# A mixture-of-experts tail on one core: TensorE's tiles in loops, scores in four PSUM banks, ScalarE's tile in another order, two scatters a tile

**Profile.** How to read it: one execution, slowest core, us unless ns; L and a number is a source line. 1 busy time by engine, 2 the same in 40 slices (tenths; PEclk the granted TensorE clock), 3 DMA queues, 4 the chain that set the end, 5 groups by cost and what they waited for, 6 DMA issues and landing times.

```text
span 2719.9 us, 33721 instructions
## 1 busy us (share of the span) xinstructions
PE 2402.3 (88%) x10438; PEld 1892.9 (70%) x10438; DVE 2054.5 (76%) x3817; ACT 1145.4 (42%) x2430; POOL 1004.4 (37%) x665
## 2 busy tenths in 40 slices
PE   4987888999899787979998989888789999999996
PEld 3767766566456566767776877776667778777775
DVE  4877714666478864888888888867579989888898
ACT  2232033444311143227676667776333333333333
POOL 2013104422022320774866867678222222222221
PEclk8988998999999988989999989999899999999998
DMA  7546754432032325658989989899999999999996
GB/s 277 214 158 249 275 220 137 141 124 94 31 131 102 136 78 177 148 145 272 314 274 316 301 278 301 273 305 324 349 367 389 385 392 393 393 391 380 393 395 249
DMA packets 276215, 698.50 MB, mean 257 GB/s; under 512 B 52833, under 2 KB 164833, under 8 KB 234849
## 3 DMA queue, kind: packets, MB, share of 16 engines
q1 hardware_dynamic: 182624, 384.03, 39.7%
q0 software_dynamic: 74496, 270.70, 28.9%
q10 hardware_dynamic: 18944, 41.95, 4.3%
HBM read 614.67 MB, written 81.92 MB: 256 GB/s over the span
## 4 chain that ended last, share of the span: by engine, by line
PE 46%; DVE 18%; DMA 15%; issue 6%; DVEq 6%; POOL 4%; ACT 3%; ACTq 2%; SPq 1%; PEldq 0%; PEld 0%; POOLq 0%
PE ps L899 24%; DMA raw<-in_table 10%; PE ps L590 7%; PE ps L575 4%; DVE arena L1482 3%; DVEq L1846 2%; POOL gate_scratch L2046 2%; PE ps L602 2%; DMA arena<-in_weights 2%; DVE t_lo L1851 2%; PE ps L939 2%; ACTq L1333 1%; DMA rows<-in_rows,pick_e 1%; DVE g_acc L1834 1%; DVE rows L1825 1%
## 5 line engine op out<-in xcount | busy, mean ns | idle before, releaser
L2035 POOL DMA_INDIRECT rows<-in_rows,pick_e x256 | 307.4, 1201 | 737.2 <-DVE g_acc L1834 678.1
L1261 ACT CAST t_hi<-raw 128x1024 fp32r<-128x1024 f32 x256 | 268.9, 1050 | 624.5 <-PE ps L899 517.1
L2046 POOL DMA_INDIRECT gate_scratch<-cell_g,cell x256 | 457.2, 1786 | 158.1 <-DVE cell_g L1820 82.2
L899 PE MATMUL ps<-n_hi,t_hi 128*128 128x512 f32 x1024 | 416.7, 407 | 32.2 <-ACT gate_in L1266 19.1
L899 PE MATMUL ps<-t_hi,c_hi 128*128 128x512 f32 x1024 | 403.5, 394 | 45.6 <-DVE c_lo L1775 45.6
L1970 POOL TENSOR_TENSOR w_lo<-ring,w_hi 128x1024 fp32r<-128x1024 f32 x76 | 191.0, 2520 | 665.7 <-ACT w_hi L1014 558.7
L899 PE MATMUL ps<-n_lo,t_hi 128*128 128x512 f32 x1024 | 408.0, 398 | 0.0
L899 PE MATMUL ps<-n_hi,t_lo 128*128 128x512 f32 x1024 | 407.1, 398 | 0.0
L899 PE MATMUL ps<-t_lo,c_hi 128*128 128x512 f32 x1024 | 400.7, 391 | 0.0
L899 PE MATMUL ps<-t_hi,c_lo 128*128 128x512 f32 x1024 | 400.5, 391 | 0.0
L1834 DVE SCALAR_TENSOR_TENSOR g_acc<-rows,small,g_acc 128x1024 f32<-128x1024 f32 x254 | 326.3, 1285 | 98.1 <-ACT small L1334 81.5
(11 more groups left out here) (206 smaller groups left out, 3793.7 us busy)
## 6 DMA issues: line engine op xcount, KB each, us to landing
raw<-in_table SPq DMA_DIRECT2D x256, 512.0 KB, 9.9
ring<-in_weights SPq DMA_DIRECT2D x44, 2048.0 KB, 8.6
act_scratch<-gate_in SPq DMA_DIRECT2D x128, 256.0 KB, 4.4
act_in<-act_scratch SPq DMA_DIRECT2D x128, 256.0 KB, 10.0
gate_in<-gate_scratch SPq DMA_DIRECT2D x32, 1024.0 KB, 14.0
arena<-in_weights ACTq DMA_DIRECT2D x24, 1024.0 KB, 9.4
gate_scratch<-score_in SPq DMA_DIRECT2D x16, 1024.0 KB, 12.6
gate_scratch<-staged ACTq DMA_DIRECT2D x8, 2048.0 KB, 10.3
```

The lines of the kernel that those rows point to most:

```text
L899: last = mm(out, a, b_, start=start and x == 0, stop=stop and x == len(pairs) - 1, skip_group_check=True)
L1261: copy(t_hi[:, K % 3, :], raw[:, K % 4, :]).then_inc(hi_ready, 1)
L2035: G.indirect_dma_start(rows[:, j % 4, :], None, rows_in, bass.IndirectOffsetOnAxis(ap=pick_e[:, j:j + 1], axis=0)).then_inc(row_in[j % 4], 16)
L2046: G.indirect_dma_start(gate_cells, bass.IndirectOffsetOnAxis(ap=cell[:, n:n + 1], axis=0), cell_g[:, n:n + 1], None, compute_op=ALU.add).t ...
```

**Old kernel.**

| | us |
|---|---|
| three runs | 2717.22, 2724.94, 2725.82 (median 2724.94) |
| the profiled execution, its own time | 2721.77 |
| its span, first to last instruction | 2719.9 |
| TensorE busy in it | 2402.3 (88%) |
| VectorE busy | 2054.5 (76%) |
| ScalarE busy | 1145.4 (42%) |
| GpSimd busy | 1004.4 (37%) |

**Task.**

```python
def chunk(xc):                                     # 128 tokens
    q = (xc @ w_q).reshape(TOKEN_CHUNK, PEER_HEADS, 2, PEER_HALF)
    s = jnp.einsum('thpd,hpnd->thpn', q, keys)
    top_s, top_i = lax.top_k(s, PEER_TOPK)          # 16 of 128, twice
    cand = top_s[:, :, 0, :, None] + top_s[:, :, 1, None, :]
    best_s, best_j = lax.top_k(cand.reshape(..., 256), PEER_TOPK)
    ...
    expert = i1 * PEER_KEYS + i2                    # one of 16384
    g = jax.nn.softmax(best_s, axis=-1)
    act = gelu(einsum('thkd,td->thk', u_tab[expert], xc)) * g
    return einsum('thk,thkd->td', act, v_tab[expert])
x = x + gt2 * peer;   y = rmsnorm(x, g_final)
```

**Patch.** Six edits. `score` writes to bank 6, 7, 0 or 1 by `k % 4`, and waits for the gelu of tile k-4 where it waited for that of k-2. TensorE's program, before a straight line of 256 tiles, has loops: five rounds of 12 score tiles (28 to 87, with six gate steps each), two rounds of 12 (98 to 121, with twelve gate steps each), and twenty rounds of six combine tiles (4 to 123); the numbers waited for are computed in registers there. ScalarE's tile begins with `gelu(k - 1)`; `exp_pair` and `exp_block` come after `gathered`, and `exp_pair` takes the pair of tile k-2. VectorE's `weigh_pair` comes a tile later too. GpSimd knows a pair a tile later, and sends 3 scatters a tile before tile 24 and on even tiles from 96, and 2 otherwise.

```diff
--- before.py
+++ after.py
@@ -345,6 +345,9 @@
             if k < 26 or k > 121 or (k < 90 and k % 2):
                 return ()
             return ((k - 26) // 2,) if k < 90 else (k - 58,)
+
+        def score_bank(k):
+            return (6, 7, 0, 1)[k % 4]
 
         def bank_of(tb):
             return (4 + 2 * tb) % 8
@@ -900,15 +903,15 @@
                               skip_group_check=True)
                 return last
 
-            def score(k, t):
+            def score(k, n):
 
                 pe.wait_ge(lo_ready, k + 1)
-                after(pe, gelu_done, k - 1)
+                after(pe, gelu_done, k - 3)
                 pairs = []
                 for c in range(KC):
-                    uh, ul = t_hi[:, k % 3, c * P:(c + 1) * P], t_lo[:, k % 3, c * P:(c + 1) * P]
+                    uh, ul = t_hi[:, n % 3, c * P:(c + 1) * P], t_lo[:, n % 3, c * P:(c + 1) * P]
                     pairs += [(uh, n_hi[:, c, :]), (uh, n_lo[:, c, :]), (ul, n_hi[:, c, :])]
-                products(ps[:, t % 2, :], pairs, True, True).then_inc(tile_done, 1)
+                products(ps[:, score_bank(n), :], pairs, True, True).then_inc(tile_done, 1)
 
             def combine(k, t, start=False, stop=False):
 
@@ -921,7 +924,7 @@
                         pe.wait_ge(g_copied, STEPS)
                     ch, cl = c_hi[:, j, tb * P:(tb + 1) * P], c_lo[:, j, tb * P:(tb + 1) * P]
                     for f in range(2):
-                        vh_, vl = (x[:, (P + k) % 3, f * 512:(f + 1) * 512] for x in (t_hi, t_lo))
+                        vh_, vl = (x[:, (P + t) % 3, f * 512:(f + 1) * 512] for x in (t_hi, t_lo))
                         last = products(ps[:, bank_of(tb) + f, :], [(ch, vh_), (ch, vl), (cl, vh_)], start, stop)
                     if stop:
                         last.then_inc(last_done, 1)
@@ -951,18 +954,37 @@
 
             pe.wait_ge(keyed_copied, 16)
             all_done(pe)
-            for k in range(P):
-                score(k, k)
-                if k in TURN_AT:
-                    turn_block(1 + TURN_AT.index(k))
-                for s in steps_of(k):
-                    gate_step(s, s % 2, 1 + s // 32)
+            def scores(tiles):
+
+                for k in tiles:
+                    score(k, k)
+                    if k in TURN_AT:
+                        turn_block(1 + TURN_AT.index(k))
+                    for s in steps_of(k):
+                        gate_step(s, s % 2, 1 + s // 32)
+
+            scores(range(12))
+            scores(range(12, 24))
+            scores(range(24, 28))
+            with pe.Fori(0, 5) as i:
+                for m in range(12):
+                    score(12 * i + (28 + m), 28 + m)
+                    if m % 2 == 0:
+                        gate_step(6 * i + (1 + m // 2), (1 + m // 2) % 2, 1)
+            scores(range(88, 98))
+            with pe.Fori(0, 2) as i:
+                for m in range(12):
+                    score(12 * i + (98 + m), 98 + m)
+                    gate_step(12 * i + (40 + m), m % 2, 2)
+            scores(range(122, P))
             for t in range(4):
                 combine(t, t, start=t == 0)
-            for k in range(4, P - 4):
-                combine(k, k)
-            for t in range(4):
-                combine(124 + t, t, stop=t == 3)
+            with pe.Fori(0, 20) as i:
+                for m in range(6):
+                    combine(6 * i + (4 + m), 4 + m)
+            for k in range(P - 4, P):
+                combine(k, k, stop=k == P - 1)
+
 
 
         @block.scalar
@@ -1263,7 +1285,7 @@
             def gelu(k):
                 act.wait_ge(tile_done, k + 1)
                 after(act, act_stored[k % 4], 16 * (k // 4))
-                A(act_out[:, k % 4, :], ps[:, k % 2, :], ACT.Gelu).then_inc(gelu_done, 1)
+                A(act_out[:, k % 4, :], ps[:, score_bank(k), :], ACT.Gelu).then_inc(gelu_done, 1)
 
             def split_coef(k, t):
 
@@ -1338,17 +1360,16 @@
             split_tile(0)
             split_tile(1)
             for k in range(P):
-                t = k % 4
+                if k:
+                    gelu(k - 1)
                 split_tile(k + 2)
-                if k and pair_of(k - 1) is not None:
-                    exp_pair(pair_of(k - 1))
-                if k + 1 in TURN_AT:
-                    exp_block(0, 1, 2 + TURN_AT.index(k + 1))
                 for j in slots_of(k)[:1]:
                     if j:
                         gathered(j - 1, (j - 1) % 4)
-                if k:
-                    gelu(k - 1)
+                if k > 1 and pair_of(k - 2) is not None:
+                    exp_pair(pair_of(k - 2))
+                if k + 1 in TURN_AT:
+                    exp_block(0, 1, 2 + TURN_AT.index(k + 1))
                 if k - 1 in TURN_AT:
                     take_block(1 + TURN_AT.index(k - 1))
                 for s in steps_of(k):
@@ -1861,8 +1882,8 @@
                     if j == 0:
                         dve.wait_ge(x_in, 32)
                     use_slot(j)
-                if k and pair_of(k - 1) is not None:
-                    weigh_pair(pair_of(k - 1))
+                if k > 1 and pair_of(k - 2) is not None:
+                    weigh_pair(pair_of(k - 2))
                 if k + 1 in TURN_AT:
                     norm_block(0, 1, 2 + TURN_AT.index(k + 1), sel[:, 2, 0:P], sel_ready)
                 m, parts = search_of(k)
@@ -2054,8 +2075,8 @@
                 for j in slots_of(k):
                     if j + AHEAD < SLOTS:
                         gather(j + AHEAD)
-                known = 2 * TOPK * sum(pair_of(x) is not None for x in range(min(k, P)))
-                pace = 3 if k < DENSE or k % 2 == 0 else 2
+                known = 2 * TOPK * sum(pair_of(x) is not None for x in range(min(k - 1, P)))
+                pace = 3 if k < DENSE or (k >= 96 and k % 2 == 0) else 2
                 while sent < known and (pace > 0 or k == P - 1):
                     scatter(sent)
                     sent += 1
```

**After the run.** The edit saved 1.6% of the run time.

The changed kernel takes **2678.25 us** (median of 4 runs, 2673.46 to 2679.48); the kernel before took 2723.28 (4 runs, 2717.22 to 2725.82). The ratio is 0.9835, 95% interval 0.9813 to 0.9856. The forecast was 2688 with a range of 2674 to 2712, so the time lies 4 us above its lower end. The profiled execution of the changed kernel took 2679.48 us, its span is 2677.7; that is 42.2 less than the span of before, 2719.9.

A forecast was written before the change was run, and what follows sets the result against it. VectorE was taken to bound the kernel up to tile 105, then GpSimd, then TensorE in the combine stage; 2721.8 less 36.1 us of VectorE waits plus 2.2 for a later scatter gave 2688 us, range 2674 to 2712.

The forecast's parts named there:

- The bound up to tile 105: Score stage, tiles 24 to 105: VectorE is the limit, with 43.1 us of waits, of which 36.1 go.
- ScalarE's order: Score stage: later exponentials cut VectorE's `t_hi` waits from 20.3 us to 4 and its turned-block wait from 5.2 to 2.
- Two scatters a tile: Score stage: GpSimd keeps up without bursts, so VectorE's waits for gathered rows fall from 17.6 us to 1.
- The pair's weights a tile later: Stretch before the combine stage: one more scatter stands ahead of tile 122's gather, +2.2 us; bounds 0 and 6.5.
- Rival B: Stretch bound by GpSimd: its chain counts from its first scatter, now a tile later; 2699 us in all, chance 0.12.
- A: Score stage rival: gathers land late anyway, so 17 us of row waits stay; 2705 us in all, chance 0.12.
- C: Score stage rival: TensorE stalls on the coefficient chain instead, so nothing is gained; 2715 to 2725 us, chance 0.08.
- Four banks: Score stage: TensorE's 18.4 us of gelu waits end but it stands for `t_lo` instead; 0, bounds 0 and -18.4.
- TensorE's loops: Score and combine stages: looping TensorE's tiles costs and gives nothing, 0 us.
- Rival D: TensorE's loops: bodies don't stay in instruction memory; 2.4 to 9.9 us a jump, 2734 us if combine is hit; chance 0.10.
- the combine stage is TensorE's: Combine stage: TensorE is the limit, with 45.6 us of waits; the stage stays as before, 742 us.
- GpSimd bounds tiles 106 to 121: Stretch from 1785 to 1908 us: GpSimd's scatters and gathers are the limit, some 4 us free in 120.

**Why the prediction was right, and where it was wrong.**

**The bound up to tile 105** was right: VectorE's work stayed, its waits went, and the time went with them, 37.2 us against 36.1 forecast. **ScalarE's order:** 16.3 + 3.2 = 19.5 forecast; alone it shortens T and the two tiles behind it by 18.5 + 4.5 = 23.0, since the wait at tile 105 fell too and less was left than I had allowed. **Two scatters a tile:** 16.6 forecast, 19.8 measured alone (T 555.0 to 535.2), as some of the `t_hi` waits went as well (20.3 to 13.6). Alone the two give 21 us each; the product of their ratios, 0.9847, is the ratio of all but the loops, 0.9842. They are two causes, and they add.

**The pair's weights a tile later:** +2.2 forecast. From tile 106 to the combine stage it became 0.6 us longer. Rival B's sign did show: from VectorE's tile 106 to the last scatter it was 125.9 us and is 133.8 (123 to 127 in the four kernels without this part, 131 to 138 in seven with it). Its price didn't, since the combine stage didn't wait for that scatter: from the last scatter to the combine stage it was 44.0 us and is 36.7. The last scatter thus came 31 us earlier and not the 35 of the forecast. Of A (no row wait is left) and C nothing showed.

**Four banks:** no gain shows in the changed kernel (2677.5 with two banks, 2678.3 with four). In the kernel before they gave 3.5 us (0.5 to 6.3). My reason, that TensorE only stands elsewhere, for `t_lo`, is seen for 9.3 of the 18.4 us.
The Trainium skill's rule in Perfetto Trace Analysis, section "Matmul Optimizations", to use all eight banks, would have given the 18.4 us. The runs side with the rows: 3.5 us at best, not 18.4.

**TensorE's loops** is the term that was wrong: zero forecast, 7.6 measured in the kernel before (4 to 11), and about 5, not resolved, in the changed one. I had looked for a cost at the jump alone. That straight code could cost something was not among my cases. The combine stage gets shorter, by 4 us in the mean of the profiles, and all of that in waits for `c_lo`. Part of it is bytes that don't have to be fetched: 23 of the 36 packets fall in this stage, 0.38 MB, 1.0 us at 385 GB/s. The rest is open, as are the 2.5 us in T of the loops alone; no run separates them. Rival D was right as a mechanism and wrong as to where it bites: a body of 2900 instructions pays 4.6 us of waits at a jump, 6.7 with the slower clock behind it, within the 2.4 to 9.9 that I had set; bodies of 300, 700 and 800 show no gap at theirs.
On this the Trainium skill, Runtime: NRT & Kernel Launch, section "Instruction fetch mechanics", has two sentences. The window of 512 instructions disagrees with the loops of 700 and 800, which repeat without a load. TensorE's 2048 instructions agree with every loop here, 2900 included.

**The step that failed in the reading**, though no number hung on it, is "the combine stage is TensorE's". I took TensorE's 705 of 737 us and its waits for `c_lo` as a sign of a bound with some stalls. TensorE's 127 tiles need 692 us. With the slots moved and 32 MB less the stage shrank from 752 to 705 us, and only then was it TensorE's; so most of what lay above came from the transfers. The forecast of no change there came out, with only part of its reason. "GpSimd bounds tiles 106 to 121" was half of the truth: without the eight extra gathers, 12.5 us of GpSimd's time, the stretch of 16 tiles fell by 22 to 26 us. VectorE waits 33 to 34 us for rows to land there in the kernel before and in the changed one, and has 20 us less work without the eight slots; the runs don't divide these.

**The sum.** Of the 42.2 us between the profiled executions, 37.2 are tiles 24 to 105 (36.1 forecast), -0.6 the stretch behind (-2.2), 3.5 the combine stage and end (0), 2.1 the start (0). The 8 us by which the profiled execution did better than the sum are thus 1.1, 1.6, 3.5 and 2.1; the 2.1 are the scatter of the trunk, which is luck. No version with the computation whole was faster than the changed kernel by more than the noise.

**What to carry to other kernels.**

When a stage has several engines near their limit, cut it at the tile where the limit changes, and credit an edit only with the waits of the engine that is the limit; two causes that make waits of different kinds there can be summed. Read GB/s of every stage before calling it an engine's: if it is at the best rate seen, try fewer bytes before another order; here four other versions gave nothing, and slots moved into the stage came back as their bytes. The DMA share alone doesn't tell: it was 1.00 in a stretch where TensorE was busy 93.97 of 94 us. In a program of tiles like this one, an operation that needs another engine's latest result can go a tile later than where it first can run, behind what the others wait for; for the pairs' exponentials that was worth some 20 us.

**What the runs showed of the hardware.**

- Loop bodies of some 300, 700 and 800 instructions on TensorE run again with no gap, and no q8 packet starts in the 337 us of the 700 one. One of 2900 waits 0.90 and 3.73 us at its jump back, and the clock is low for 3 us behind it.
- Straight code for the 256 tiles, some 12000 matmuls and weight loads, cost 7.6 us (4 to 11) in the kernel before against loops; q8 moves 73 packets in place of 37.
- As a mean of the combine stage the transfers ran at 379 to 387 GB/s in all thirteen kernels that fetch whole tiles, whatever the order, straight or looped. Fortieths of the span reach 397.
